# Hybrid encoder step on one core: later prompt items scale their probabilities on ScalarE and multiply with the values standing

## The edit

For the 24 later items, ScalarE multiplies the probabilities in place by the inverse row sum before TensorE turns them. The product with the values swaps its operands: the values are the loaded weights and the turned probabilities move, so that the result comes out already turned, and ScalarE copies it straight into `qT`. The scaling of the result's rows and their turn are left out for these items. In ScalarE's queue the scaling of item `s-1` stands before the exponential of item `s`.

```diff
             def turn_probs(s):
                 kind, a, h = att[s]
-                pe.wait_ge(exp_done, n_exp_done[s])
+                if s < S1:
+                    pe.wait_ge(exp_done, n_exp_done[s])
+                else:
+                    pe.wait_ge(probs_scaled, n_probs_scaled[s])
...
                 o = psum[:, 6 + s % 2, :]
-                if kind == "p":
+                if s >= S1:
+                    for i in range(a + 1):
+                        last = pe.matmul(o[:, 0:P], vtok[:, i, P * (h // R):P * (h // R) + P],
+                                         probsT[s % 2][:, i, :], start=(i == 0), stop=(i == a))
+                elif kind == "p":
...
-                if s >= 3:
+                if 3 <= s < S1 + 3:
                     turn_rows(s - 3)
...
                 o = psum[:, 6 + s % 2, 0:P]
+                if s >= S1:
+                    act.activation(qT[:, h, P * a:P * a + P], o, ACT.Copy).then_inc(out_taken, 1)
+                    return
                 act.wait_ge(sum_inverse, n_sum_inverse[s])
                 act.activation(o_row[s % 2][:, :], o, ACT.Copy, scale=stat[:, 3, s:s + 1]).then_inc(o_scaled, 1)
...
+            def scale_probs(s):
+
+                act.wait_ge(sum_inverse, n_sum_inverse[s])
+                row = probs[s % 2][:, 0:P * (att[s][1] + 1)]
+                act.activation(row, row, ACT.Copy, scale=stat[:, 3, s:s + 1]).then_inc(probs_scaled, 1)
+
             for s in range(NA + 3):
+                if S1 < s <= NA:
+                    scale_probs(s - 1)
                 if s < NA:
...
-                if s >= 3:
+                if 3 <= s < S1 + 3:
                     take_turned(s - 3)
```

More of the change, by code:

```diff
@@ L335, in bass_hybrid_step @@
         smp = [2 * b + 1 for b in range(NB)]
+        probs_scaled, n_probs_scaled = sem("probs_scaled"), counts(range(S1, NA))
         bias_ready, n_bias_ready = sem("bias_ready"), counts(["p0", "s", "p1", "p2", "p3"])
@@ L344, in bass_hybrid_step @@
         out_taken, n_out_taken = sem("out_taken"), counts(range(NA))
-        o_scaled, n_o_scaled = sem("o_scaled"), counts(range(NA))
-        o_turned, n_o_turned = sem("o_turned"), counts(range(NA))
+        o_scaled, n_o_scaled = sem("o_scaled"), counts(range(S1))
+        o_turned, n_o_turned = sem("o_turned"), counts(range(S1))
         s_key = [sem(f"s_key{i}") for i in range(KV)]
```

## The computation

```python
logits = jnp.einsum('bqgrd,bqkgd->bqgrk', qg.astype(jnp.float32), kg.astype(jnp.float32)) * (HEAD_DIM ** -0.5)
logits = jnp.where(valid[:, :, None, None, :], logits, NEG_INF)
p = jax.nn.softmax(logits, axis=-1).astype(v.dtype)
o = jnp.einsum('bqgrk,bqkgd->bqgrd', p, vg)
```

## Where the time went without the edit

| | |
|---|---|
| median of three runs | 1606.08 us |
| profiled execution: its own time / its span | 1607.44 / 1605.7 us |
| busy over the span: PE, DVE, ACT, POOL | 98%, 66%, 39%, 10% |
| 252 to 270 us (most of the 384-key items): PE, DVE, ACT busy of 18.00 us | 17.02, 17.21, 12.92 us |
| 270 to 292 us (most of the 512-key items): PE, DVE, ACT busy of 22.00 us | 21.68, 14.00, 13.78 us |
| granted TensorE clock in both stretches | 1.00 |

### Profiler output for the unedited kernel

How to read it: one execution, slowest core, us unless ns; L and a number is a source line. 1 busy time by engine, 2 the same in 40 slices (tenths; PEclk the granted TensorE clock), 3 DMA queues, 4 the chain that set the end, 5 groups by cost and what they waited for, 6 DMA issues and landing times.

```text
span 1605.7 us, 23131 instructions
## 1 busy us (share of the span) xinstructions
PE 1581.2 (98%) x9549; PEld 1455.2 (91%) x9558; DVE 1052.6 (66%) x1680; ACT 627.6 (39%) x959; POOL 164.1 (10%) x269
## 2 busy tenths in 40 slices
PE   9999899999999999999999999999999999999998
PEld 9589667999999999999999899999999999999997
DVE  5489777557873677357758546657763777367754
ACT  6478556434331233133444443333321333133441
POOL 1000000021100111001212100121100110010200
PEclk9999999999999999999999999999999999999999
DMA  7202761121222221211321313212222122121321
GB/s 230 80 27 68 298 229 41 53 79 53 79 85 73 79 74 65 99 53 66 119 88 53 128 45 104 93 65 79 79 79 79 53 80 93 67 78 59 103 92 50
DMA packets 28281, 141.24 MB, mean 88 GB/s; under 512 B 3488, under 2 KB 7200, under 8 KB 15504
## 3 DMA queue, kind: packets, MB, share of 16 engines
q1 hardware_dynamic: 26384, 131.61, 23.7%
q10 hardware_dynamic: 1024, 5.35, 0.9%
q0 software_dynamic: 768, 2.81, 0.5%
HBM read 134.19 MB, written 5.43 MB: 87 GB/s over the span
## 4 chain that ended last, share of the span: by engine, by line
PE 91%; DVE 5%; issue 2%; ACT 1%; DMA 1%; SPq 0%; POOL 0%; ACTq 0%; DVEq 0%
PE psum L752 19%; PE psum L750 15%; PE psum L753 15%; PE psum L751 14%; PE psum L754 10%; PE psum L826 6%; PE psum L847 3%; PE psum L929 2%; DVE stat L1478 1%; DVE score_p L1609 1%; DVE best L1603 1%; PE psum L673 1%; PE psum L883 1%; PE psum L703 1%; PE psum L589 1%
## 5 line engine op out<-in xcount | busy, mean ns | idle before, releaser
L1529 DVE TENSOR_TENSOR w_lo<-w_raw,w_hi 128x2048 fp32r<-128x2048 f32 (+1 forms) x101 | 227.1, 2248 | 97.4 <-ACT w_hi L1186 97.2
L752 PE MATMUL psum<-a_two,w_hi 128*128 128x512 f32 x720 | 281.7, 391 | 0.0
L1186 ACT ACTIVATE w_hi<-w_raw 128x2048 fp32r<-128x2048 f32 (+2 forms) x102 | 189.6, 1859 | 176.7 <-PE psum L754 165.4
L752 PE MATMUL psum<-g_two,w_hi 128*128 128x512 f32 x656 | 257.2, 392 | 0.0
L750 PE MATMUL psum<-a_two,w_hi 128*128 128x384 f32 x720 | 246.4, 342 | 1.4 <-DVE xT L1732 0.7
L753 PE MATMUL psum<-a_two,w_lo 128*128 128x384 f32 x720 | 243.0, 337 | 0.0
L751 PE MATMUL psum<-a_two,w_hi 128*128 128x384 f32 x720 | 242.0, 336 | 0.0
L750 PE MATMUL psum<-g_two,w_hi 128*128 128x384 f32 x656 | 221.9, 338 | 1.1 <-DVE xT L1732 0.7
L753 PE MATMUL psum<-g_two,w_lo 128*128 128x384 f32 x656 | 221.3, 337 | 0.0
L751 PE MATMUL psum<-g_two,w_hi 128*128 128x384 f32 x656 | 220.7, 336 | 0.0
L754 PE MATMUL psum<-a_two,w_lo 128*128 128x256 f32 x720 | 202.3, 281 | 0.0
(11 more groups left out here) (251 smaller groups left out, 2658.8 us busy)
## 6 DMA issues: line engine op xcount, KB each, us to landing
w_raw<-in_weights SPq DMA_DIRECT2D x89, 1024.0 KB, 4.8
key_b<-in_keyT SPq DMA_DIRECT2D x8, 1024.0 KB, 10.3
w_raw<-in_weights SPq DMA_DIRECT2D x8, 768.0 KB, 4.3
val_b<-in_val ACTq DMA_DIRECT2D x5, 1024.0 KB, 5.9
w_raw<-in_weights SPq DMA_DIRECT2D x9, 512.0 KB, 4.4
val_b<-in_val SPq DMA_DIRECT2D x3, 1024.0 KB, 11.0
xT<-in_xT SPq DMA_DIRECT2D x2, 1280.0 KB, 7.0
out_yT<-xT SPq DMA_DIRECT2D x8, 320.0 KB, 2.2
```

The costliest lines, as they stand in the source:

```text
L752: pe.matmul(both, w_h, x[:, :, SPLIT:T], start=first, stop=False, skip_group_check=True)
L1186: act.activation(w_hi(u)[:, 0:n], w_raw[u % 2][:, 0:n], ACT.Copy).then_inc(w_hi_ready, 1)
L1529: dve.tensor_tensor(w_lo(u)[:, 0:n], w_raw[u % 2][:, 0:n], f32(w_hi(u)[:, 0:n]), ALU.subtract)\
```

## Expected

The prediction took TensorE to bound the 512-key items and VectorE's search the 384-key ones. Losses of 1.2, 2.1 and 1 us summed to 4.3 us, giving 1610.4 us, range 1604.5 to 1614.5.

## Timing with the edit

About level: a run takes 0.41% more time than it did.

The changed kernel takes 1613.27 us (median of five, 1612.14 to 1614.15) against 1606.64 us for the kernel before in the same runs. The ratio is 1.0041, 95% interval 1.003 to 1.0052: 6.6 us slower. The profiled execution has a span of 1611.9 us.

The account below looks back on a forecast made before the run.

Parts of the forecast that it names:

- The mechanism: Later attention items: the turn waits for inverse sum and scaling, closing a two-step loop; 5.3 us for 512 keys, 4.7 for 384.
- 512 keys: 512-key attention items: turn starts 2.9 us after the logits, not 2.51; 0.15 us a step slower, 1.2 us over eight items.
- 384 keys: 384-key attention items: late inverse sum, scaling and TensorE's round make 2.35 us a step; 0.3 slower, 2.1 us over seven items.
- 256 keys and the item behind the weight split: 256-key items and the item behind the 2.2 us weight split, where the inverse sum comes late: 1 us together, estimated.
- the sum: Forecast total over the 24 later attention items: 4.3 us slower.
- The way to the other side: Inverse sums come earlier, waits hide behind other items, 24 row turns (2.6 us) are gained: about 1603.5 us; faster 0.12.

## Afterwards

### Why the prediction was right, and where its sizes were off

The main cause of the slowdown: the scaling of an item's probabilities by the inverse row sum now sits between its exponential and the turn (the transpose) of the probabilities, and TensorE, whose queue is in order, stands still at that turn, with the next product and the next logits behind it. TensorE waited 10.7 us there, where it had waited 2.2 us in all before; with the same scaling done at the same place in ScalarE's queue but not waited for, the kernel took 1604.10 us, 2.6 us less than before (ratio 0.9984). So about 9.2 us were lost to the latency, and 2 to 3 us gained by the other half of the change, the swapped product without a row turn.

The Trainium skill, PSUM — Partial Sum Buffer, section Engine vs sequencer instructions, says that ScalarE's and VectorE's queues are strictly first in, first out, and that matmuls start and complete in program order. The traces agree: in one 512-key step the turn waited until 286.47, and the product of the older item, whose turned probabilities had been copied by 285.64, started only behind it, at 286.96.

Point by point, where an item is one head over one block of 128 queries, with 256, 384 or 512 keys (eight items of each), and a step is the distance from one item's row maximum to the next:

- *The mechanism.* The prediction closed a loop over two steps: logits, maximum, exponential, inverse sum, scaling, turn, and then a round of TensorE to the logits two items later. It is what the trace shows: 5.49 us for two 512-key steps, where 5.3 had been forecast, and 4.91 us for two 384-key steps, where it had been 4.7. The forecast of 1610.4 us had the direction right and was 2.9 us short: a loss of 4.3 us was forecast and 6.6 measured, and the kernel before itself took 0.6 us more than the median that the forecast started from. A range 10 us wide held the miss.
- *512 keys: 0.15 us a step forecast, 1.2 us in all.* Measured 2.75 against 2.51 us, 0.24 a step where the rhythm is steady; from the first of these maxima to the last the time grew from 17.03 to 19.58 us, by 2.55 us, of which 0.96 lie in the first two steps, behind VectorE's 2.22 us weight split. Two things were off. The scaling was priced as the plain copy of 512 columns, 0.59 us; it takes 0.72, which is most of the 0.19 us by which two steps were forecast too short. And VectorE's late inverse sum was named as what holds the scaling, but that is only one of two limits that end together: in one item the inverse sum was there at 288.21, and ScalarE, back to back from the exponential through two copies of older items, got to the scaling at 288.24. Taking away one of the two alone gave nothing: with a constant in place of the inverse sum these steps still took 5.48 us for two, and with the scaling moved up right behind its exponential, but by the real inverse sum, it started 2.06 us after the maximum as before. With the constant and the scaling moved up two steps took 5.06.
- *384 keys: 0.3 us a step forecast, 2.1 us over seven.* Measured 17.14 against 14.31 us from the first maximum to the last, 0.40 a step, 2.8 us. The late inverse sum was the right reason here: ScalarE idles 0.37 us for it in one item, and with a constant in its place the same stretch took 15.33 us. The scaling took 0.61 us, where it had been put at three quarters of 0.59.
- *256 keys and the item behind the weight split: 1 us together, an estimate.* This was the term most too small. The 256-key items alone went from 16.26 to 18.49 us (first maximum to the first 384-key one), 2.2 us; at the split, where the scaling came 1.52 us late, it is the 0.96 us named above. Together that is 3.2 us.
- *What the sum left out.* From the last maximum on TensorE works without a gap, and from there to VectorE's second addition to `xT` behind attention the changed kernel needs 17.72 us, 18.28 before: 0.6 us are gained at the end, where row turns are left out (with them put back beside the scaling it took 18.41). It hid a part of the missing loss: 2.23 + 2.83 + 2.55 - 0.56, and 0.02 between the 384-key and the 512-key items, make 7.07 us in the two profiles, where the medians of the runs lie 6.6 apart.
- *The way to the other side.* A gain of 2.6 us from the 24 row turns if the waits hid behind other items. They don't hide, but the size of the gain is about right: without the scaling the kernel took 1603.66 us, 2.7 us less than before by the ratio and 2.3 by the traces. Its sources are not 24 equal parts: nothing for the 384-key items (17.48 us to the first 512-key maximum, 17.50 before), where VectorE's search paces them, 0.5 us for the 256-key and 1.0 for the 512-key items, and 0.7 at the end.

How the 9.2 us split depends on what is removed first. Without the wait for the inverse sum, 3.2 us go; then, with the scaling moved up right behind its exponential, 3.6 us; the last 2.5 us are what is left over, put down to the scaling's own duration (the traces give 3.3, 3.1 and 2.9). But with the scaling moved up and the inverse sum still real, the kernel took 1613.78 us, nothing better than the change as it was: ScalarE then stood for 14.4 us waiting for VectorE, and the older items' copies waited behind it. That VectorE can give the inverse sum earlier without losing elsewhere was not tried, and the swap of the product was not run apart from the row turn that it makes needless.

### What to carry to other kernels

In this pipeline, work moved from behind a matmul to in front of it changed sides: behind, TensorE waited 1.4 us for it; in front, 10.7 us, although the engine that does it had room. So price the loop, not the busy time: from the queue order of every engine, add up what stands between one item's logits and the instruction that blocks the in-order queue, including other items' work queued ahead of it. An operand that comes from a third engine brings that engine's queue into the loop as well, and where two such chains end together, shortening one alone gives nothing, as with the scaling that was moved up here (1613.78 us against 1613.27).

### What the runs showed of the hardware that had not been expected

A per-row scale has a price on ScalarE. Two copies of 128 x 128 from PSUM into the same tile: with a scale operand of one value a row, in the kernel before, and without it, in the kernel that scales the probabilities but keeps the row turn:

```profile
L1102 ACT ACTIVATE o_row<-psum,stat 128x128 f32<-128x128 f32 x26 | 9.7, 375 | 2.7 <-PE psum L710 1.8 <-PE psum L703 0.9
L1106 ACT ACTIVATE o_row<-psum 128x128 f32<-128x128 f32 x23 | 6.5, 282 | 0.6 <-PE psum L707 0.2
```

They are 93 ns apart. That is most of the 0.13 us by which the scaling of 512 columns (0.72) exceeds the plain copy of as many (0.59), which the prediction had taken for its price. For the rest there is a difference that no run separates: the copy reads PSUM, the scaling SBUF. The Trainium skill, ScalarE: Activation LUTs, section What ACT_TABLE_LOAD costs, states that each operand of one value per partition adds about 93 ns; these rows agree.

Which operand stands and which moves made no difference to TensorE: with 128 columns on either side, the logits behind a 512-key product start 0.90 us after it in both kernels (286.35 to 287.25 before, 286.96 to 287.86 after).

10.7 us of waits in pieces of at most 1.5 us did not lower TensorE's granted clock, which stayed at 1.00 (the level of 2.4 GHz) in the windows shown. But one pause of that size went with a fall elsewhere: in the profile of the kernel before TensorE, 5.95 us busy of 6.00 from 220 to 226 us, paused 1.55 us up to 228.82, and from 229.8 to 232 us the granted clock was 0.50 (1.2 GHz). In the profile of the changed kernel the same pause, 1.55 us, left it at 1.00. This lies ahead of the stretches compared above and moved the later items of the kernel before by about 1.6 us; no run shows why only one of the two fell.
